# Expert loop of a hybrid attention and MoE layer: finer interleaving of the third and fourth token groups, slots returned one by one, scatters of a fixed 128 indices

### What is the reference?

```python
def moe_ffn(h, w_router, b_router, w_gate_up, b_gate_up, w_down, b_down):
    logits = (h @ w_router) + b_router
    top_vals, top_idx = lax.top_k(logits, 4)
    gates = jax.nn.softmax(top_vals, axis=-1)
    # assignments sorted by expert; per expert e, xs = its tokens' rows
    def expert_block(args):
        xb, e = args
        gu = xb @ w_gate_up[e] + b_gate_up[e]          # 1024 -> 2048
        gate = jnp.minimum(gu[:, 0::2], 7.0)
        up = jnp.clip(gu[:, 1::2], -7.0, 7.0)
        act = gate * jax.nn.sigmoid(1.702 * gate) * (up + 1.0)
        return act @ w_down[e] + b_down[e]             # 1024 -> 1024
    # out[token] += gate * row
```

### Which lines change?

- TensorE: the gate/up matmuls of the third and fourth groups ran behind the second and the fourth part, on two parts at once. Now they run behind each part, on that part alone.
- The four gate/up slots came back as two and two (during the third part and at the end of the fourth). Now each comes back by itself: three during the part that follows it, the last at the end.
- ScalarE: two conditionals of an item with the same condition are joined into one.
- GpSimd: a scatter had 64, 96 or 128 indices, chosen by branches on the item's count. Now it has 128 always, with no branch.

```diff
--- before.py
+++ after.py
@@ -517,17 +517,6 @@
             gather(idx[0], BLK)
             pool.wait_ge(count_ready, 1)
 
-            def by_count(i, do, slots):
-                more = pool.value_load(more_sb[0:1, i:i + 1], min_val=0, max_val=1)
-                most = pool.value_load(most_sb[0:1, i:i + 1], min_val=0, max_val=1)
-                with pool.If(more):
-                    with pool.If(most):
-                        do(slots, BLK)
-                    with pool.Else():
-                        do(slots, BLK - QUAD)
-                with pool.Else():
-                    do(slots, PAIR)
-
             pool.wait_ge(idx_ready, 2)
             pool.wait_ge(xt_done, 1)
             pool.wait_ge(paused, 1)
@@ -549,7 +538,7 @@
                 if i > 0:
                     pool.wait_ge(scattered, i * 16)
                 pause(1)
-                by_count(i, scatter, idx[i % 4])
+                scatter(idx[i % 4], BLK)
 
             pool.wait_ge(items_ready, 1)
             over = pool.value_load(n_items_sb[0:1, 1:2], min_val=0, max_val=EXTRA_MAX)
@@ -792,14 +781,14 @@
                 copy_pair(0).then_inc(act_ready, 1)
                 with act.If(more):
                     quad_sigmoid(i)
-                with act.Else():
-                    act.sem_inc(quad_s, 2)
-                sigmoid(i, 1)
-                act.wait_ge(turned, 2 * i + 2)
-                with act.If(more):
+                    sigmoid(i, 1)
+                    act.wait_ge(turned, 2 * i + 2)
                     copy_quads()
                     copy_pair(1).then_inc(act_ready, 1)
                 with act.Else():
+                    act.sem_inc(quad_s, 2)
+                    sigmoid(i, 1)
+                    act.wait_ge(turned, 2 * i + 2)
                     copy_pair(1).then_inc(act_ready, 1)
                 if i < NE - 1:
                     read_out(i, more)
@@ -1571,8 +1560,8 @@
                         q = 2 * p + h
                         last = nc.tensor.matmul(sc_bank[p][h * PAIR:(h + 1) * PAIR, :], x[:, 2 * j + r, 0:PAIR],
                                                 w[:, r, q * 512:(q + 1) * 512], start=False, stop=(j == 3 and r == 1))
-                    if p == 0 and r == 0 and j == 2:
-                        last.then_inc(gu_free, 2)
+                    if p == 0 and r == 0 and j > 0:
+                        last.then_inc(gu_free, 1)
                     if p == 1 and r == 0 and j == 3:
                         last.then_inc(quad_gu_done, 1)
                 return last
@@ -1645,10 +1634,9 @@
                         pair_part(i, 1, x, j)
                     else:
                         last.then_inc(gu_done, 1)
-                    if j % 2 == 1:
-                        when("more", lambda: quad_gu(i, 0, x, range(2 * j - 2, 2 * j + 2)))
-                        when("most", lambda: quad_gu(i, 1, x, range(2 * j - 2, 2 * j + 2)))
-                pair_part(i, 1, x, 3).then_inc(gu_free, 2)
+                    when("more", lambda: quad_gu(i, 0, x, [2 * j, 2 * j + 1]))
+                    when("most", lambda: quad_gu(i, 1, x, [2 * j, 2 * j + 1]))
+                pair_part(i, 1, x, 3).then_inc(gu_free, 1)
                 next_slots()
                 await_y(i)
                 down_bias(i)
```

### What did one profiled run look like?

How to read it: one execution, slowest core, us unless ns; L and a number is a source line. 1 busy time by engine, 2 the same in 40 slices (tenths; PEclk the granted TensorE clock), 3 DMA queues, 4 the chain that set the end, 5 groups by cost and what they waited for, 6 DMA issues and landing times.

```text
span 1414.8 us, 18860 instructions
## 1 busy us (share of the span) xinstructions
PE 1305.8 (92%) x6926; PEld 519.0 (37%) x6926; DVE 471.5 (33%) x1300; ACT 261.8 (19%) x605; POOL 137.3 (10%) x183
## 2 busy tenths in 40 slices
PE   7999997999699999999999998989898999989883
PEld 3444554555233333333343333323232333333221
DVE  2024556445541343223242322313141423223113
ACT  2034444331010111011020101101010201011003
POOL 1000000027000001010010001010000100010100
PEclk9999998999799999999999999999999999999997
DMA  8122111025799899999999999999999999999983
GB/s 298 60 103 76 60 60 60 1 84 233 295 392 417 344 417 413 419 408 426 409 415 417 412 416 412 414 408 416 403 403 416 400 414 402 418 402 402 403 332 120
DMA packets 58986, 452.81 MB, mean 320 GB/s; under 512 B 11764, under 2 KB 11764, under 8 KB 25856
## 3 DMA queue, kind: packets, MB, share of 16 engines
q1 hardware_dynamic: 47936, 426.97, 73.3%
q0 software_dynamic: 7888, 16.94, 4.7%
q10 hardware_dynamic: 3024, 6.97, 1.3%
HBM read 444.92 MB, written 17.06 MB: 327 GB/s over the span
## 4 chain that ended last, share of the span: by engine, by line
PE 63%; DMA 28%; DVE 4%; ACT 2%; issue 2%; SPq 0%; POOLq 0%; DVEq 0%; POOL 0%; ACTq 0%
DMA ring<-in_w_gate_up_dram 24%; PE bank L1572 19%; PE bank L1373 8%; PE bank L1595 8%; PE bank L1618 7%; PE bank L1455 4%; PE bank L1370 4%; PE bank L1633 4%; PE bank L1393 1%; PE bank L1430 1%; PE bank L1412 1%; DMA ring<-acc_rows 1%; PE bank L1601 1%; DMA h_rows<-ring 1%; PE bank L1607 1%
## 5 line engine op out<-in xcount | busy, mean ns | idle before, releaser
L1572 PE MATMUL bank<-ring,big 128*64 128x512 f32 x2048 | 463.3, 603 | 31.4 <-DMA ring<-in_w_gate_up_dram 31.3
L1572 PEld LDWEIGHTS bank<-ring,big 128*64 128x64 f32 x2048 | 143.1, 138 | 334.4 <-issue 274.6
L1618 PE MATMUL bank<-ring,big 128*64 128x512 f32 x1024 | 241.2, 604 | 18.6 <-DMA ring<-in_w_down_dram 16.4
L1192 DVE TENSOR_SCALAR big<-bank 128x256 f32<-128x256 f32 x64 | 27.0, 422 | 421.9 <-PE bank L1572 421.2
L1618 PEld LDWEIGHTS bank<-ring,big 128*64 128x64 f32 x1024 | 68.0, 137 | 144.7 <-issue 132.9
L1595 PE MATMUL bank<-ring,big 128*32 128x512 f32 x1024 | 115.8, 593 | 0.0
L1373 PE MATMUL bank<-ring 128*128 128x512 f32 x256 | 113.6, 602 | 0.0
L748 ACT ACTIVATE big<-big 128x256 f32<-128x256 f32 x64 | 26.7, 417 | 462.9 <-DVE big L1192 462.9
L477 POOL TENSOR_TENSOR pausing<-onesrow 1x1 f32<-1x1 f32 x65 | 12.3, 189 | 874.7 <-DVE idx L1087 376.3
L1228 DVE TENSOR_SCALAR big<-bank,gate 64x512 f32<-64x512 f32 x32 | 24.1, 752 | 183.4 <-PE bank L1618 183.2
L1373 PEld LDWEIGHTS bank<-ring 128*128 128x128 f32 x256 | 48.7, 193 | 58.7 <-issue 58.7
(11 more groups left out here) (211 smaller groups left out, 1056.4 us busy)
## 6 DMA issues: line engine op xcount, KB each, us to landing
ring<-in_w_gate_up_dram SPq DMA_DIRECT2D x128, 2048.0 KB, 34.5
ring<-in_w_down_dram SPq DMA_DIRECT2D x64, 2048.0 KB, 36.6
ring<-in_w_in_dram SPq DMA_DIRECT2D x6, 2048.0 KB, 14.2
ring<-in_w_out_dram SPq DMA_DIRECT2D x2, 2048.0 KB, 8.3
ring<-in_x_dram SPq DMA_DIRECT2D x4, 512.0 KB, 5.7
ring<-negc_rows ACTq DMA_DIRECT2D x1, 2048.0 KB, 7.0
h_rows<-ring ACTq DMA_DIRECT2D x4, 512.0 KB, 4.3
acc_rows<-ring ACTq DMA_DIRECT2D x4, 512.0 KB, 11.0
```

Source lines behind the costliest of these rows:

```text
L1572: last = nc.tensor.matmul(sc_bank[p][h * PAIR:(h + 1) * PAIR, :], x[:, 2 * j + r, 0:PAIR], w[:, r, q * 512:(q + 1) * 512], start=False, st ...
L1618: last = nc.tensor.matmul(down_bank[half * PAIR:(half + 1) * PAIR, :], actT[:, q // 2, jj, (q % 2) * PAIR:(q % 2 + 1) * PAIR], w[:, q % 2, ...
```

### How long did it take before?

| | |
|---|---|
| median of 3 runs | 1415.68 us (1414.71 to 1416.38) |
| the profiled execution's own time | 1416.71 us |
| its span in the profile | 1414.8 us, 18860 instructions |
| busy: PE, PEld, DVE | 1305.8 us (92%), 519.0 us (37%), 471.5 us (33%) |
| busy: ACT, POOL | 261.8 us (19%), 137.3 us (10%) |
| chain that ended last | PE 63%, DMA 28%, DVE 4%, ACT 2% |
| HBM traffic | read 444.92 MB, written 17.06 MB: 327 GB/s over the span |
| TensorE waits for gate/up loads | 31.3 us in 22 waits |
| TensorE waits for down loads | 16.4 us in 16 waits |

### Did it help?

Change in run time: +1.8%.

The changed kernel takes 1440.93 us (1440.67 to 1442.99, 4 runs) against 1415.2 us of the kernel before in the same runs: ratio 1.0185, 95% interval 1.0173 to 1.0198. It is 25 us slower, a small change, but far outside the spread of either kernel's runs.

The account below looks back on a forecast made before the run. It took weight transfers on full DMA engines to bound the expert loop from 720 us; 1415.7 - 0.6 - 1.3 + 0.5 + 2.3 = 1416.6, lowered to 1415.5 us as the last two were high guesses; 8 in 10 between 1411.5 and 1419.

Parts of the forecast that it names:

- the price of the wider scatters: GpSimd's scatters: 1,472 more indices, all of skipped rows, estimated at 25 ns of one engine each, 2.3 us over sixteen.
- the worst case: Strongest way to slower: a skipped index costs 135 ns, as queue 0's mean packet; 12.4 us lost, 1427 us.
- the premise that the DMA engines are full: Expert loop from 720 us: all sixteen engines full in stretches such as 848 to 880 us, TensorE waits for loads.
- Slots given back earlier: Weight loads: earlier slots only lengthen the line; only item 3's first slot helps, behind the hole, about 0.6 us.
- The hole stays: Weight loads, 472 to 480 us: share 0.65, worth 2.8 us, stays because item 2's down slots return late.
- Branches and shorter matmul runs: TensorE: four more branches an item stay hidden; shorter third and fourth group runs may cost 0.5 us before the hole.
- The last scatter leaves 1.3 us sooner after its pause: GpSimd, on the chain ahead of the load of the sums: no branches before the last scatter, 1.3 us gained.

### Why was the prediction wrong?

The forecast was 1415.5 us, no change; the changed kernel took 1440.93 us.

**The main cause is the width of the scatters.** Scatters of 128 indices alone, on the kernel before, took 1440.85 us against 1415.82 us; everything else of the change, without them, took 1414.56 us, ratio 0.9998 (0.9988 to 1.0007) to the same kernel. In the DMA records the number of indices of a scatter decides how its valid rows, those that are not skipped, are shared among the sixteen DMA engines. With 64 indices, 62 rows lay on all sixteen, up to 4 on each; with 128, 61 rows lay on eight, up to 8 on each. A light expert, one of at most 64 rows, has 54 on average in the records, so an engine's mean share goes from 54/16 = 3.4 rows to 54/8 = 6.8 on the eight. At 327 ns a row in the DMA records that is 1.1 us more on those engines in each of 16 scatters. In the 14 scatters that had 96 indices, an engine's largest share goes from 6 to 8 rows in the records (69 rows: 11 x 6 and 3 before; 8 x 8, 4 and 1 in the changed kernel), 0.65 us. Together 27 us, an estimate from these numbers, where 25 were measured. By this account, which no run shows by itself, a weight load of 2 MB has landed only when its slowest engine is done, so the delay goes into the loop undiminished, while the other engines run ahead until their line is empty.

**What shows it.** In the DMA records a light expert's scatter of 64 indices has 8 to 13 valid rows under way at its fullest moment (overlaps of up to 40 ns aside) and takes 3.6 us (median) from first to last; one of 128 never has more than 8 and takes 7.0 us. From 854 to 856 us the changed kernel's DMA share is 0.49 (1.04 before), and its records have exactly eight engines busy for 12.1 us between 750 and 1300 us and fewer than eight for 0.3 us; before, never under eleven. Over the loop an engine's mean idle time grows by 21.1 us of the 24.3 us that the loop grows; the rest is in weight packets, and why they take longer stays open. It is not the number of skipped indices: with the scatters' counts kept and at least as many skipped indices issued as scatters of their own, the kernel took 1418.76 us, at full DMA share, and in its trace it is level with the kernel before up to GpSimd's last DMA (1405.85 us to 1405.86). It is the same half of the engines from one DMA to the next: 672 of 778 rows of a light item's scatters are on the eight engines of the gather ahead. The hole fits: of the 47 rows that the gather issued at 849.82 us moved by 858 us, 41 are on the eight engines that are busy at 855 us. The lag builds up over many items and comes due when the loads end: in the last 30 us before the last weight packet is done, at most nine engines are busy during 18.4 us, and during 10.3 us in the kernel before.

**The step that failed** is the price of the wider scatters. They were priced by what a skipped index itself takes: 25 ns of one engine each, spread over all sixteen, 2.3 us in all, and in the worst case 135 ns each, 12.4 us. The 25 ns were taken from no row, and even so were too high; an 8-byte packet of a skipped index takes about 10 ns in the records, 1472 x 10 / 16 = 0.9 us. What was not asked is where the valid rows go when the index list is made longer around them. Both the sum and that worst case divided by sixteen, which is right only while all sixteen carry the same. For that reason the premise that the DMA engines are full, so that only the sum of their work counts, gave no warning: the work of gathers and scatters hardly changed (57.7 us an engine to 58.4), its share among the engines did.

**Slots given back earlier gain nothing: right.** The forecast was that the line of loads only becomes longer. In the kernel with everything but the scatters, the median landing time from 720 to 1360 us rose from 38.6 to 40.8 us and the rate stayed at 410 to 412 GB/s. The 0.6 us that an earlier slot was to bring behind the gap in the weight loads at 472 to 480 us is too small to be seen in that kernel's ratio.

**The hole stays: right in what ends it, wrong in its size.** The forecast was that the one gap in the weight loads, from 472 to 480 us, stays as it is, because item 2, the largest, gives its down slots back late. They do come back at nearly the same time: TensorE's last down matmuls of that item start at 476.94 us (477.32 before). But the DMA share from 472 to 480 us went from 0.65 to 0.37. By this reading the item's gate/up slots come back and are filled sooner, so the line runs dry sooner. It cost nothing visible: with everything of the change but the scatters the share there is 0.31, and the time that of the kernel before.

**Branches and shorter matmul runs: right.** The forecast was that four more branches an item stay hidden. A light item's 64 gate/up matmuls take 13.90 us in both kernels, with four branches among them or eight. The gate/up matmuls of item 2, the longest, went from 28.56 us (434.21 to 462.77) to 29.14 us (433.26 to 462.40), 0.6 us for the finer runs, where 0.5 was forecast.

**The last scatter leaves 1.3 us sooner after its pause: right, and given back at once.** The wait before its issue fell from 1.82 to 0.56 us, but its landing took 12.68 us instead of 9.12. With the load of the sums (17.84 to 16.43 us), from the issue of the last scatter to the end the kernel took 52.2 us instead of 50.0.

### What carries over to other kernels?

Where loads are shared out over all DMA engines, as here, count the work of the most loaded engine, not the sum. Padding a scatter with skipped indices was almost free in packets here and still dear: it changed how the valid rows are dealt to the engines, from up to 4 on all sixteen to up to 8 on eight. The sign was a long landing time (42 us) together with a DMA share under 1 (0.95), dipping to a half where half of the engines had run dry. A change of an index count is best tried on each DMA by itself: a narrower scatter was 25 us faster here, a narrower gather 21 us slower.

### What did the runs show of the hardware that was not expected?

- With gathers of 64 or 96 indices instead of 128, the kernel before took 1436.33 us instead of 1415.5, and the changed one 1463.52 instead of 1440.93. DMA shares stayed at 1.01 in the first (402 and 398 GB/s for 416 and 410), and 16 KB weight packets took 762 ns while rows of a gather were under way, 630 ns with gathers of 128, and 617 ns at other times. Narrow scatters show nothing of this: with them, in the kernel before, the rate is 410 GB/s from 912 to 1040 us. Why the packets slow down was not tried.
- A skipped index of a scatter-add is a packet of 8 bytes and about 10 ns, and yet the page's count of HBM bytes written grows as if 4 KB had been: 17.06 to 23.09 MB, 6.03 MB for 1,472 indices. Queue 0's own bytes stay at 16.95 MB. Gathers count alike: with 1,440 indices fewer, all skipped ones, the bytes read fall from 444.92 to 439.02 MB, 4 KB for each. The HBM counts are thus not ones of bytes moved.
- The kernel before has the same kind of lag, by this reading from its gathers of 128, which put up to 8 rows on each of eight engines (61 rows: 7 x 8 and 5). Inside the loop it leaves hardly an engine idle, as the line of loads is long enough for those ahead (landing times up to 44.4 us from 720 to 1360 us, shares of 0.99 to 1.01). It shows when the loads end: in the last 30 us before the last weight packet is done, at most nine engines are busy during 10.3 us, and during only 3.4 us with gathers by count. The changed kernel's loads take up to 46.0 us to land, and engines run dry inside the loop already. That it is the depth of the ring which sets this limit was not tried.
- GpSimd's closing DRAIN took 5.38 us in six of the kernels and 7.91 us in the one that issues 31 more indirect DMAs.
